# Attention scores as plain fp32 products over row halves, instead of fp32r products of split operands

### What is the reference?

```python
# differential attention: 4 heads, 2 components each, HEAD_DIM = 64, SEQ = 1024
s = jnp.einsum('bhcqd,bhckd->bhcqk', qblk, k).astype(jnp.float32) * scale + bias[None, :, None]
p = jax.nn.softmax(s, axis=-1)
a = p[:, :, 0] - lam * p[:, :, 1]
return jnp.einsum('bhqk,bhkv->bhqv', a.astype(v.dtype), v)
...
# neighbourhood attention: 8 heads, window of 8 rows x 16 columns of the 16 x 64 grid
s = jnp.einsum('bhcd,bhicjd->bhcij', q_r, k_win).astype(jnp.float32) * scale
s = s + bias.transpose(0, 2, 1, 3)[None]
p = jax.nn.softmax(s.reshape(B, NA_HEADS, GRID_W, kr * NA_COLS), axis=-1)
```

### What does the change do?

The split of q and k is gone, with its tensors. ScalarE copies the projections to fp32 tensors qT and kT (one copy of 128 x 512 where there were four of 64 x 512 for k and two for q), and VectorE has no part in it. A score is one plain fp32 product with 64 rows, partitions 0 to 63 for component or head 0 and 64 to 127 for 1. The two are issued in turn, product by product, into their own banks, and the scores of a tile wait until VectorE has read both components or heads of the tile before. The number of idle transposes ahead of the experts goes from 35 to 39.

```diff
-WARM = 35
-COPIES, SPLITS = 14, 12
+WARM = 39
+COPIES = 6
...
+        qT, kT = arena[:, 0:S], arena[:, S:2 * S]
...
             def score(out, c2, t, first, w):
-                pe.matmul(out, q_parts[:, c2, t * P:(t + 1) * P], k_high[:, c2, first:first + w],
-                          start=True, stop=False)
-                return pe.matmul(out, q_parts[:, c2, t * P:(t + 1) * P], k_low[:, c2, first:first + w],
-                                 start=False, stop=True)
+                rows = slice(c2 * HD, (c2 + 1) * HD)
+                return pe.matmul(out, qT[rows, t * P:(t + 1) * P], kT[rows, first:first + w], start=True, stop=True)
...
                 def scores(t):
-                    for c2 in range(2):
-                        if t >= 1:
-                            pe.wait_ge(diff["biased"], i * 16 + 2 * (t - 1) + c2 + 1)
-                        for n in range(2):
+                    if t >= 1:
+                        pe.wait_ge(diff["biased"], i * 16 + 2 * t)
+                    for n in range(2):
+                        for c2 in range(2):
                             last = score(bank(2 * c2 + n), c2, t, n * HALF, HALF)
-                        last.then_inc(diff["scores"], 1)
+                            if n == 1:
+                                last.then_inc(diff["scores"], 1)
...
-                def scores(u):
-                    t, c2 = divmod(u, 2)
+                def scores(t):
                     first, width, _ = na_window(t)
-                    b = 2 * (u % 2)
-                    if u >= 2:
-                        pe.wait_ge(na["biased"], i * 16 + u - 1)
+                    if t >= 1:
+                        pe.wait_ge(na["biased"], i * 16 + 2 * t)
                     at, w = na_place(width)
                     for a in range(0, width, w):
-                        last = score(bank(b, 2)[:, at + a:at + a + w], c2, t, first + a, w)
-                    last.then_inc(na["scores"], 1)
+                        for c2 in range(2):
+                            last = score(bank(2 * c2, 2)[:, at + a:at + a + w], c2, t, first + a, w)
+                            if a + w == width:
+                                last.then_inc(na["scores"], 1)
...
                 scores(0)
-                scores(1)
                 project_values(1, (0, 1), na)
                 for u in range(16):
                     turn(u)
-                    if u + 2 < 16:
-                        scores(u + 2)
+                    if u % 2 == 0 and u + 2 < 16:
+                        scores(u // 2 + 1)
...
-                    for h in range(2):
-                        for half in range(2):
-                            copied(act.activation(k_high[half * HD:(half + 1) * HD, h, cols],
-                                                  bank(n)[h * HD:(h + 1) * HD, :], ACT.Copy))
+                    copied(act.activation(kT[:, cols], bank(n), ACT.Copy))
...
-                    for h in range(2):
-                        copied(act.activation(q_parts[h * HD:(h + 1) * HD, h, cols],
-                                              bank(2 + n)[h * HD:(h + 1) * HD, :], ACT.Copy, scale=QSCALE))
+                    copied(act.activation(qT[:, cols], bank(2 + n), ACT.Copy, scale=QSCALE))
...
-            def split(i, ns):
...
-                split(i, diff)
...
-                split(i, na)
```

More of the change, by code:

```diff
@@ L161, in encoder_layer @@
         hT = sb("hT", [P, KD, S])
-        with nc.sbuf_tensor("q_parts", [P, 2, S], F32R) as q_parts, nc.sbuf_tensor("k_high", [P, 2, S], F32R) as k_high, \
-                nc.sbuf_tensor("k_low", [P, 2, S], F32R) as k_low:
-            pass
         arena = sb("arena", [P, 3 * 8192])
@@ L304, in encoder_layer @@
         norms = [stage_sems(sem, f"norm{i}", "squared rinv scaled turned copied") for i in range(3)]
-        na = stage_sems(sem, "na", "w_in tab_in proj proj_copied split scores biased exp turned turned_copied out out_copied")
-        diff = stage_sems(sem, "diff", "w_in proj proj_copied split scores biased exp comb turned turned_copied out out_copied squared meansq")
+        na = stage_sems(sem, "na", "w_in tab_in proj proj_copied scores biased exp turned turned_copied out out_copied")
+        diff = stage_sems(sem, "diff", "w_in proj proj_copied scores biased exp comb turned turned_copied out out_copied squared meansq")
         mixed = stage_sems(sem, "mix", "wout_in sub_rinv scaled turned copied made added")
@@ L766, in diff_head @@
                 project_values(0, range(4), diff)
-                pe.wait_ge(diff["split"], i * SPLITS + SPLITS)
+                pe.wait_ge(diff["proj_copied"], i * COPIES + 4)
                 def scores(t):
-                    for c2 in range(2):
-                        if t >= 1:
-                            pe.wait_ge(diff["biased"], i * 16 + 2 * (t - 1) + c2 + 1)
-                        for n in range(2):
+                    if t >= 1:
+                        pe.wait_ge(diff["biased"], i * 16 + 2 * t)
+                    for n in range(2):
+                        for c2 in range(2):
                             last = score(bank(2 * c2 + n), c2, t, n * HALF, HALF)
-                        last.then_inc(diff["scores"], 1)
+                            if n == 1:
+                                last.then_inc(diff["scores"], 1)
                 def turn(t):
@@ L826, in na_pair @@
                 project_values(0, range(4), na)
-                pe.wait_ge(na["split"], i * SPLITS + SPLITS)
-                def scores(u):
-                    t, c2 = divmod(u, 2)
+                pe.wait_ge(na["proj_copied"], i * COPIES + 4)
+                def scores(t):
                     first, width, _ = na_window(t)
-                    b = 2 * (u % 2)
-                    if u >= 2:
-                        pe.wait_ge(na["biased"], i * 16 + u - 1)
+                    if t >= 1:
+                        pe.wait_ge(na["biased"], i * 16 + 2 * t)
                     at, w = na_place(width)
                     for a in range(0, width, w):
-                        last = score(bank(b, 2)[:, at + a:at + a + w], c2, t, first + a, w)
-                    last.then_inc(na["scores"], 1)
+                        for c2 in range(2):
+                            last = score(bank(2 * c2, 2)[:, at + a:at + a + w], c2, t, first + a, w)
+                            if a + w == width:
+                                last.then_inc(na["scores"], 1)
                 def turn(u):
```

### Where does the old version spend its time?

One profiled execution on the slowest core, in us unless ns is written; L12 is line 12 of the kernel. 1 busy time (PEld: TensorE's weight loads), 2 busy tenths in 40 slices (PEclk: granted clock), 3 DMA queues, 4 the chain that ended last, 5 costly groups with the idle time before them and its releaser, 6 DMA issues.

```text
span 2593.3 us, 43689 instructions
## 1 busy us (share of the span) xinstructions
PE 2507.2 (97%) x15681; PEld 1973.2 (76%) x15682; DVE 987.4 (38%) x2423; ACT 587.7 (23%) x1103; POOL 352.9 (14%) x526
## 2 busy tenths in 40 slices
PE   7999999999998969999999999999999999999997
PEld 5777778887544758878878787887888788878875
DVE  3554464444221523433323334333223432333434
ACT  4554454443112401111101111111111111111112
POOL 3000000000000240211211121211111121111213
PEclk9999999999999969999999999999999999999998
DMA  6111011100101346996966899989677997777995
GB/s 194 45 44 44 20 57 49 48 24 23 59 1 65 114 141 235 338 327 220 326 227 225 289 340 323 321 293 325 225 259 245 333 318 266 251 280 265 335 329 199
DMA packets 254538, 519.87 MB, mean 200 GB/s; under 512 B 40784, under 2 KB 67120, under 8 KB 254480
## 3 DMA queue, kind: packets, MB, share of 16 engines
q1 hardware_dynamic: 223856, 470.11, 50.6%
q0 software_dynamic: 18144, 42.68, 7.0%
q10 hardware_dynamic: 12480, 6.29, 0.9%
HBM read 489.15 MB, written 44.78 MB: 206 GB/s over the span
## 4 chain that ended last, share of the span: by engine, by line
PE 94%; issue 2%; DVE 2%; ACT 1%; DMA 1%; POOL 1%; SPq 0%; DVEq 0%; POOLq 0%; ACTq 0%
PE PS L1061 41%; PE PS L1073 17%; PE PS L736 8%; PE PS L744 4%; PE PS L910 4%; PE PS L1084 3%; PE PS L792 2%; PE PS L860 2%; PE PS L751 2%; PE PS L753 2%; PE PS L846 1%; PE PS L1037 1%; PE PS L925 1%; PE PS L970 1%; PE PS L782 1%
## 5 line engine op out<-in xcount | busy, mean ns | idle before, releaser
L1061 PE MATMUL PS<-hT,arena 128*128 128x128 f32 (+2 forms) x8192 | 1054.3, 291 | 6.5 <-issue 3.3
L1061 PEld LDWEIGHTS PS<-hT,arena 128*128 128x128 f32 x8192 | 1047.6, 191 | 11.4 <-DVE hT L1699 6.2
L1073 PE MATMUL PS<-arena,work 128*128 128x512 f32 x1024 | 451.9, 594 | 0.0
L1715 DVE TENSOR_SCALAR hT<-PS,b1T 128x192 f32<-128x192 f32 x256 | 107.0, 418 | 717.0 <-PE PS L1061 717.0
L1327 ACT ACTIVATE hT<-hT 128x192 f32<-128x192 f32 x256 | 92.9, 363 | 1253.4 <-DVE hT L1717 1253.4
L1073 PEld LDWEIGHTS PS<-arena,work 128*128 128x128 f32 x1024 | 189.7, 190 | 220.7 <-issue 220.7
L736 PE MATMUL PS<-hT,arena 128*128 128x512 f32 x512 | 222.0, 593 | 1.5 <-DVE hT L1396 1.5
L736 PEld LDWEIGHTS PS<-hT,arena 128*128 128x128 f32 x512 | 96.4, 190 | 118.5 <-issue 116.7
L593 POOL DMA_INDIRECT total<-hT x31 | 50.7, 1634 | 896.8 <-DVE hT L1729 840.8
L1739 DVE TENSOR_TENSOR hT<-PS,work 32x256 f32<-32x256 f32 x256 | 107.2, 419 | 63.1 <-PE PS L1084 48.9
L744 PEld LDWEIGHTS PS<-arena,hT 128*128 128x128 f32 x1024 | 118.1, 192 | 5.2 <-issue 3.8
(11 more groups left out here) (208 smaller groups left out, 2313.4 us busy)
## 6 DMA issues: line engine op xcount, KB each, us to landing
arena<-in_w SPq DMA_DIRECT2D x128, 2048.0 KB, 12.5
arena<-in_w SPq DMA_DIRECT2D x32, 4096.0 KB, 17.4
work<-in_b SPq DMA_DIRECT2D x32, 512.0 KB, 18.1
arena<-in_w_in SPq DMA_DIRECT2D x12, 512.0 KB, 5.2
arena<-in_w_in ACTq DMA_DIRECT2D x12, 512.0 KB, 5.2
work<-na_bias SPq DMA_DIRECT2D x4, 1472.0 KB, 5.9
total<-xres SPq DMA_DIRECT2D x9, 512.0 KB, 4.5
xres<-in_x SPq DMA_DIRECT2D x8, 512.0 KB, 12.0
```

The costliest lines, as they stand in the source:

```text
L1061: last = pe.matmul(bank(m % 2)[:, g * CAP:g * CAP + cols], buf[:, k, g, (m % 4) * P:(m % 4 + 1) * P], xT[:, k, 0:cols], start=(k == 0), st ...
L1073: last = pe.matmul(bank(2 + h), actT[:, k, 0:P], wD[:, k, h * HALF:(h + 1) * HALF], start=(k == 0), stop=(k == KF - 1))
L1715: dve.tensor_scalar(ep[:, m % 2, 1, :], bank(m % 2)[:, CAP:2 * CAP], b1T[:, bass.ds(e * 16 + 8 + m, 1)], 1.0 + LIMIT, ALU.add, ALU.min)
```

### How long did it take before?

| | |
|---|---|
| median of 3 runs | 2595.66 us (2586.71 to 2598.26) |
| profiled execution, its time | 2595.11 us |
| its span | 2593.3 us |
| PE busy | 2507.2 us (97%) |
| DVE busy | 987.4 us (38%) |
| ACT busy | 587.7 us (23%) |
| share of PE in the chain that ended last | 94% |
| L751 and L753, the score products, busy | 88.8 and 80.6 us, 224 each |
| stretch 64 to 600 us (attention and what follows it), granted clock | 1.00 |

### What was predicted before the run?

TensorE was taken to bound attention, VectorE nearly as full. The wait (+10 us), changes between full array and halves (+9) and a neighbourhood gain of about 4 summed to +15: 2611 us, 8 times in 10 between 2592 and 2655.

### Faster or slower?

The kernel now needs 1.7% more time.

The changed kernel takes 2637.73 us (median of 4 runs, 2633.24 to 2642.41) against 2595.81 us for the kernel before: a ratio of 1.0168, with a 95% interval of 1.0136 to 1.0200. It is slower by 42 us, 1.7%.

The account below looks back on a forecast made before the run.

Parts of the forecast that it names:

- The halves would overlap: Attention scores: products on the two row halves run side by side, 1.74 us a differential tile, gaining only 0.2 us.
- Copies and splits were hidden: Removed copies and splits of q and k: hidden behind the projections, so removing them gives nothing.
- a loop of about 5.0 us: Differential heads: scores wait until VectorE has read both components; handover about 5.0 us against 4.54, +10 us.
- A change of form: TensorE changing between full array and row halves: 0.15 us for each of 64 groups of scores, +9 us.
- slack in the loop: Neighbourhood attention: has slack in the loop of scores waiting for VectorE, so it gains about 4 us.
- the sum of 15 us: Whole kernel: the predicted net slowdown of +15 us, giving 2611 us.
- its three terms: Whole kernel: +10 us for the differential wait, +9 for changes between full array and halves, neighbourhood gain about 4.

### Why was the prediction right in direction and too small?

**The main cause.** The change takes 42 us, and the attention stages 45.1 us, because the scores of a tile now come as one block, on row halves. The block itself is no shorter, 1.92 us against 1.93, so nothing pays for what comes with it. In parts:

- 20.8 us come from the order and waits of the scores. In a differential head a tile's scores now wait until VectorE has read both components of the tile before, and TensorE idles; in neighbourhood attention the second head's scores no longer fill the time until the next transposes can start. With the new order and waits alone, on the old products, attention is 20.8 us longer (10.2 in the differential heads, 10.6 in neighbourhood attention) and the median 20.7.
- 14.1 us more come from the halves in the differential heads. Both components are finished together, so VectorE starts later than with the old products (0.25 us after the end of the scores, not 0.11 before it), and the tile goes from 4.90 to 5.23 us; over five tiles of each of four heads that is 6.7 us. The granted clock falls to 0.50 once a head, and that tile takes 6.35 us where it would take 5.23: 4 x 1.12 = 4.5 us. The rest, about 3 us, is the change between full array and halves where it stands open, next to the value projections.
- 10.2 us more come from the halves in neighbourhood attention, where a tile goes from 4.79 to 5.10 us. Most of that is the price of the change between full array and halves: with one 8-column product a tile on 64 rows instead of 128 put into the kernel before, this stage took 9.0 us more.

In the differential heads the same extra product cost 8.3 us, 17.3 us in both stages. That sum is no part of the 45.1 us as it stands: in the changed kernel TensorE idles 0.43 us ahead of the scores of a steady differential tile anyway, and most of the price falls into that time.

Point by point:

- *The halves would overlap, so products would cost little.* Right: a tile's eight passes take 1.92 us, and 3.49 where a wait kept the halves apart. I had 1.74; so the products gain nothing over the 1.93 of the fp32r form, where I had allowed 0.2 us a tile.
- *Copies and splits were hidden.* Right: 67 us of VectorE work and 37 us of ScalarE work went, and from the last scores of one differential head to the first of the next, where they stood, it takes 46.71 us against 46.52 before.
- *The wait for both components closes a loop of about 5.0 us.* The mechanism was right: with 0.25 us taken out of the loop, the period fell from 5.23 to 4.98 us. The size was short: 5.23, because the scores take 1.92 and the handover 0.25. I had +10 us for it. With the order and waits alone it was 10.2 us. In the changed kernel it was 16.9 us: 2.07 us a head in three steady tiles (3 x 0.69) and 2.15 us a head from the scores of tile 2 to those of tile 4 (5.22 and 5.23 us, without the fall of the clock, where it took 2.83 and 5.47).
- *A change of form costs 0.15 us, 9 us in all.* No row showed that term; it was mis-sized. By itself it measured 0.27 us, 17.3 us in all; in the changed kernel about 3 us of it show in the differential heads and 9 to 10 us in neighbourhood attention. The Trainium skill says in "TensorEngine Tiling (Array Packing)", section Tiling Modes, that a change of tiling mode drains TensorE. The traces agree that a change costs time: a group of 32 value passes between two blocks of scores takes 3.77 us with the scores on halves and 3.49 with the old ones.
- *Neighbourhood attention has slack in the loop and gains 4 us.* This is the step that failed; it lost 20.8 us. The loop over the maximum has slack there, as I said, but I did not look at what stands between scores and the next transposes. Moving the second head's scores up takes 0.61 us of cover away from a chain of 3.26 us (bias, exponential, copy, transpose). In 24 of 32 tiles TensorE then idles, mostly for 0.31 us, and the last product before the idling shows its whole duration, 1.23 us for a group that took 1.06 when products followed. A tile of 4.28 us became 4.79 by the order alone, and 5.10 with the halves.
- *Not foreseen: the clock.* After 2.21 us of idling the granted clock fell to 0.50 for 3.41 us in every differential head of the changed kernel, 4.5 us in all. With the order and waits alone the idling is 1.90 us and the clock fell in no head; with the changed kernel's wait cut short by 0.25 us it is 1.96 us, and the clock fell in two of four heads.
- *The range held, the sum did not.* 2637.73 us lies between 2592 and 2655, but the sum of 15 us had one of its three terms with the wrong sign and the other two too small for the changed kernel, and missed the clock; that the range was wide enough is as much luck as judgement.
- *Not foreseen: the experts became shorter, by 9.4 us.* The kernel before has one expert that takes 8.3 us longer than the same one in the changed kernel (55.4 against 47.1 us from one expert's down projection to the next), with TensorE idle for 1.28 us ahead of a run of products and for 4.20 us in the middle of it; after that the granted clock is 0.50 and the last 41 products take twice their time. VectorE's last result for them was written by 1301.47 us in its timeline, and the idle time runs to 1306.23:

```profile
1300.54 1.50 PE L1084 MATMUL PS<-arena,work 128*32 128x256 f32 x23 [1.28 <-issue]
1306.23 4.85 PE L1084 MATMUL PS<-arena,work 128*32 128x256 f32 x41 [4.20 <-issue]
```

In the changed kernel the same 64 passes take 3.6 us, without a gap. This is no gain from plain fp32 scores or from the idle transposes: two kernels that differ from the one before only by an extra product of 8 columns ahead of each tile's scores kept the fp32r scores and the 35 transposes, and their experts take 1626.4 us, like the changed kernel's 1625.3 and unlike the 1634.7 of before. The stall is in the traces of the kernel before and of the one with order and waits alone, and in none of the others. In both, one 16 KB packet of the DMA queue that the profile's page calls "instruction" starts during the long gap and ends 1.5 us before TensorE goes on (1303.7 to 1304.7 us in the kernel before), and the changed kernel has no such packet in this part. The kernel with the extra product over all rows has dozens there and no stall, so that the loading of instructions is what TensorE waits for is a lead, not shown; it stays open. Each kernel has one trace, and the runs of the kernel before spread over 11 us, so the stall may differ from run to run. By the traces the change would have cost some 8 us more without it, and the kernel with the extra product over all rows fits this: its attention is 12.4 us longer than before, its median only 6.5 us. The stretch between attention and experts took 296.6 to 301.4 us in the seven kernels; why it varies was not looked into.

### What carries over to other kernels?

Products on different row halves run side by side, but the results arrive together at the end of the block: before pairing them, ask who starts on the first one early today, and what the second one's products are covering. Count the trips between the full array and halves, and price each, here at 0.2 to 0.3 us; a small pair between full-array work pays that every time, unless the engine idles there anyway. When work is moved up in one engine's order, look at the place it left as well as at the wait it gets.

### What was not expected of the hardware?

- Order in the program does not decide whether halves overlap. In the changed kernel with the old order and waits put back, four passes of one half stand ahead of four of the other, and all eight still took 1.92 us where both halves were free to start, and the two passes that signal the end of their component, fourth and eighth in the program, both started in the last pair, 0.01 us apart. A semaphore wait ahead of the second four does decide it: held up by 0.49 us, the eight took 2.41 us, and held up until the first four had started, 3.49. The Trainium skill ("TensorE: Matmul & The Clock Gate", Part 3) says that matmuls keep strict FIFO order in start and end. Here the second half's passes started beside the first half's, ahead of passes that stand before them in the program; the measurement decides.
- A pass of 512 columns of plain fp32 costs 0.43 us whether it has 128 or 64 rows (222.0 us for 512 passes of the projections; starts of 179.26 and 179.69 us in a block of scores whose halves did not overlap). Only the overlap pays.
- How small an idle time went ahead of a fall of the granted clock: 2.21 us in all four heads of the changed kernel, 1.96 us in two of four where its wait for VectorE was cut short by 0.25 us, while after 1.90 us, in the kernel before with the new order and waits, there was none. The heads with 1.96 us show that the length of the idle time does not decide it alone. Each fall was to 0.50 (1.2 GHz) for 3.41 us, and cost 1.12 us in the changed kernel and 1.35 us with the shorter wait.
